# A two-layer encoder step on one core: gain before the first projection, norm after it, and another order of the stick-breaking steps

### What is the reference?

```python
def rms_norm(x, g):
    y = xf * lax.rsqrt(jnp.mean(xf * xf, axis=-1, keepdims=True) + EPS)
    return (y * g).astype(x.dtype)

def stick_breaking(q, k, v, q_pos, k_pos):
    z = jnp.einsum('bqhd,bkhd->bhqk', q, k) * (D_HEAD ** -0.5)
    mask = k_pos[None, :] < q_pos[:, None]
    log_stay = jnp.where(mask, jax.nn.log_sigmoid(-z), 0.0)
    csum = jnp.cumsum(log_stay, axis=-1)
    after = csum[..., -1:] - csum
    w = jnp.where(mask, jnp.exp(jax.nn.log_sigmoid(z) + after), 0.0)
    return jnp.einsum('bhqk,bkhd->bqhd', w, v)

def even_mixer(h, w_in, gq, gk, gb, ws, bs, w_out, ...):      # h = rms_norm(x, norm_mix_g[0])
    q, k, v, u, vb = split_cols(h @ w_in, EVEN_SPLITS)        # 5 x 512 columns
    q, k = rms_norm(q per head, gq), rms_norm(k per head, gk)
    att = stick_breaking(q, k, v, ...)                        # prompt; sample with 512 cached keys
    vb = rms_norm(jax.nn.gelu(vb), gb)
    gated = spatial_gate(jax.nn.gelu(u), vb, ws, bs, ...)
    return jnp.concatenate([att, gated], axis=-1) @ w_out

# x += mixer(rms_norm(x)); x += square(relu(rms_norm(x) @ w1)) @ w2; layer 1 has another mixer
```

### What does the change do?

Four things change. The gain's vector and the first unit of weights are asked for by ACT's queue before anything else of ACT. The first projection takes the two parts of x times the gain instead of those of the normalised x; the spreading of the reciprocal roots moves into the first tile of the product, ahead of its sixth part of eight. Each tile of the projection is multiplied by `rstd` as DVE reads it out of PSUM; before, ACT read the tiles out, with the gelu where there is one, and now ACT takes the gelu from SBUF in place. In the stick-breaking stage TensorE takes the `tri` sums ahead of the scores, DVE the subtraction ahead of the clamp and the maximum, and ACT the last exponential ahead of the first.

```diff
-        def gemm_tile(pe, j, slot, nk, wcol, wstep, m, rhs, dj2=0, blk=None):
+        def gemm_tile(pe, j, slot, nk, wcol, wstep, m, rhs, dj2=0, blk=None, between=None):
 
             if j >= 2:
                 pe.wait_ge(set_free[j % 2], j // 2 + dj2)
             out = psz(j)
             for k in range(nk):
+                if between is not None and k == 5:
+                    between()
                 if blk is not None:
                     tile_ready(pe, blk, k)
...
             act.wait_ge(xss_done, NTT)
-            act.activation(xss[:, 1, :], xss[:, 0, :], ACT.Sqrt, bias=eps[:, 0:1], scale=1.0 / D).then_inc(xss_done, 1)
+            act.wait_ge(xT_ready, NTT)
+            act.wait_ge(vmix, 16)
+            for k in range(KT):
+                act.activation(h[:, k, 0, :], xT[:, k, :], ACT.Copy, scale=gv[:, G_MIX + k:G_MIX + k + 1]).then_inc(hi_done, 1)
+                if k == 3:
+                    act.activation(xss[:, 1, :], xss[:, 0, :], ACT.Sqrt, bias=eps[:, 0:1],
+                                   scale=1.0 / D).then_inc(xss_done, 1)
+            act.dma_start(spill, xT[:, :, :].rearrange("p k n -> p (k n)")).then_inc(spilled, 16)
+            act.wait_ge(job_done, J_N0 + 1)
+            act.activation(tri3(rstd[:, :]), psz(J_N0), ACT.Copy).then_inc(set_free[J_N0 % 2], 1)
+
+        def dve_x_lo(dve, ch):
+            for k in range(KT):
+                dve.wait_ge(hi_done, k + 1)
+                dve.scalar_tensor_tensor(h[:, k, 1, :], xT[:, k, :], gv[:, G_MIX + k:G_MIX + k + 1],
+                                         h[:, k, 0, :].bitcast(F32), ALU.mult, ALU.subtract).then_inc(h_ready, 1)
+                if k == 4:
+                    dve_x_diag(dve, ch)
 
         def dve_x_diag(dve, ch):
...
         def act_norm(act, n):
             j = NJOB[n]
-            if n == 0:
-                act.wait_ge(xT_ready, NTT)
-                act.dma_start(spill, xT[:, :, :].rearrange("p k n -> p (k n)")).then_inc(spilled, 16)
-                act.wait_ge(job_done, j + 1)
-                act.activation(tri3(rstd[:, :]), psz(j), ACT.Copy).then_inc(set_free[j % 2], 1)
-            else:
-                for k in range(KT):
-                    x_tile_ready(act, n, k)
-                    act.activation(sq[:, k, :], xT[:, k, :], ACT.Square).then_inc(sq_done, 1)
-                act.dma_start(spill, xT[:, :, :].rearrange("p k n -> p (k n)")).then_inc(spilled, 16)
-                act.wait_ge(job_done, j + 1)
-                act.activation(tri3(rstd[:, :]), psz(j), ACT.Sqrt, bias=eps[:, 0:1],
-                               scale=1.0 / D).then_inc(set_free[j % 2], 1)
             for k in range(KT):
-                act.wait_ge(hf_done, 4 * n + k + 1)
+                x_tile_ready(act, n, k)
+                act.activation(sq[:, k, :], xT[:, k, :], ACT.Square).then_inc(sq_done, 1)
+            act.dma_start(spill, xT[:, :, :].rearrange("p k n -> p (k n)")).then_inc(spilled, 16)
+            act.wait_ge(job_done, j + 1)
+            act.activation(tri3(rstd[:, :]), psz(j), ACT.Sqrt, bias=eps[:, 0:1],
+                           scale=1.0 / D).then_inc(set_free[j % 2], 1)
+            for k in range(KT):
+                act.wait_ge(hf_done, k + 1)
...
-        def dve_spatial(dve, ch):
-            for i in range(NTT):
+        def dve_vb_read(dve, items):
+            for i in items:
                 _, m = tok(i)
                 dve.wait_ge(vb_turned, i + 1)
                 dve.tensor_copy(vb_tile(i, m), PS[0:m, 6 + i % 2, :]).then_inc(vb_read, 1)
+
+        def dve_ws(dve):
             dve.wait_ge(ws_t, 1)
             dve.tensor_copy(wsT[:, :, :], PS[:, 6, :].rearrange("p (g q) -> p g q", g=4)).then_inc(ws_rd, 1)
             dve.wait_ge(ws_t, 2)
             dve.tensor_copy(wsb[:, :, :], PS[:, 7, :].rearrange("p (g q) -> p g q", g=4)).then_inc(ws_rd, 1)
             dve.wait_ge(ws_rd, 2)
-
             dve.memset(wsT[64:128, :, 0:64], 0.0).then_inc(ws_rd, 1)
-            evacuated(dve, J_EIN + 7)
-            evacuated(dve, J_EIN + 8)
-            for i in range(NTT):
+
+        def dve_spatial(dve, items):
+            dve.wait_ge(g_done, 8)
+            for i in items:
                 c0, m = tok(i)
                 dve.wait_ge(sg_done, i + 1)
...
-                              blk=0 if n == t == 0 else None)
+                              blk=0 if n == t == 0 else None, between=(lambda: pe_x_spread(pe)) if n == t == 0 else None)
...
+        g_done = sem("g_done")
+
         def act_even_proj(act):
-            def tiles(n, s, func=ACT.Copy):
+            def gelu(n0, s):
                 for t in range(2):
-                    j = J_EIN + E_UNITS[n] + t
-                    act.wait_ge(job_done, j + 1)
-                    act.activation(tri3(Z[:, s + t, :]), psz(j), func).then_inc(set_free[j % 2], 1)
-
-            tiles(0, EVB, ACT.Gelu_apprx_tanh)
-            tiles(1, EVB + 2, ACT.Gelu_apprx_tanh)
-            evacuated(act, J_EIN + 2)
-            evacuated(act, J_EIN + 3)
+                    evacuated(act, J_EIN + n0 + t)
+                    act.activation(Z[:, s + t, :], Z[:, s + t, :], ACT.Gelu_apprx_tanh).then_inc(g_done, 1)
+
+            gelu(0, EVB)
+            gelu(2, EVB + 2)
+            act.wait_ge(g_done, 4)
             act_squares(act, EVB, EK, 4)
-            tiles(2, EU, ACT.Gelu_apprx_tanh)
+            gelu(4, EU)
             j = J_EIN + E_SVB
             act.wait_ge(job_done, j + 1)
             act.activation(tri3(r_q), psz(j), ACT.Sqrt, bias=eps[:, 0:1], scale=1.0 / 512).then_inc(set_free[j % 2], 1)
-            tiles(3, EU + 2, ACT.Gelu_apprx_tanh)
-            tiles(4, EQ)
-            tiles(5, EQ + 2)
+            gelu(7, EU + 2)
             evacuated(act, J_EIN + 11)
             evacuated(act, J_EIN + 12)
             act.wait_ge(vb_turned, NTT)
             act_squares(act, EQ, EVB, 4)
-            tiles(6, EK)
             act_root(act, r_q, J_EIN + E_SQ, 4)
-            tiles(7, EK + 2)
             evacuated(act, J_EIN + 16)
             evacuated(act, J_EIN + 17)
             act_squares(act, EK, EVB, 4)
-            act.wait_ge(sg_rd, 2 * NTT)
-            tiles(8, EV)
             act_root(act, r_k, J_EIN + E_SK, 4)
-            tiles(9, EV + 2)
 
         def dve_even_proj(dve, ch):
             ch.link(dve.tensor_scalar(gv[:, G_QA:G_QA + 1], gv[:, G_QA:G_QA + 1], HD ** -0.5, None, ALU.mult))
+            evacuated(dve, J_N0)
+            dve.wait_ge(spilled, 16)
+
+            def out(j, s):
+
+                j += J_EIN
+                dve.wait_ge(job_done, j + 1)
+                dve.tensor_tensor(tri3(Z[:, s, :]), psz(j), tri3(rstd[:, :]), ALU.mult)\
+                   .then_inc(set_free[j % 2], 1)
+
+            for t in range(4):
+                out(t, EVB + t)
+            out(4, EU)
+            out(5, EU + 1)
             evacuated(dve, J_EIN + E_SVB)
             ch.link(dve.reciprocal(r_q, r_q))
             for t in range(4):
                 dve.scalar_tensor_tensor(Z[:, EVB + t, :], Z[:, EVB + t, :], gv[:, G_VB + t:G_VB + t + 1],
                                          r_q, ALU.mult, ALU.mult).then_inc(zn, 1)
-            dve_spatial(dve, ch)
+            out(7, EU + 2)
+            out(8, EU + 3)
+            out(9, EQ)
+            dve_vb_read(dve, range(0, 3))
+            out(10, EQ + 1)
+            dve_vb_read(dve, range(3, 6))
+            out(11, EQ + 2)
+            dve_vb_read(dve, range(6, 9))
+            out(12, EQ + 3)
+            dve_ws(dve)
+            out(13, EK)
+            dve_spatial(dve, range(0, 5))
+            out(14, EK + 1)
+            dve_spatial(dve, range(5, 9))
             dve_recip(dve, r_q, J_EIN + E_SQ, 4)
+            out(16, EK + 2)
+            out(17, EK + 3)
             dve_scale(dve, EQ, G_QA, J_EIN + E_RQ, 4)
+            out(22, EV)
+            out(23, EV + 1)
             dve_spread4(dve, ch, spread4e)
             dve_recip(dve, r_k, J_EIN + E_SK, 4)
+            out(25, EV + 2)
+            out(26, EV + 3)
             dve_scale(dve, EK, G_KA, J_EIN + E_RK, 4)
...
             for it in range(NS + 4):
-                if it < NS:
-                    if it >= 2:
-                        pe.wait_ge(a_sp, it - 1)
-                    if it < NP:
-                        pe_z(pe, it)
-                    else:
-                        pe_sample_z(pe, it)
                 s = it - 3
                 if 0 <= s < NS:
                     m, c0, c1 = area(s)
...
                             mm = pe.matmul(PS[:, 4 + e, c0:c1], tri_r[0:m, :], spr[s % 3][0:m, i, e, c0:c1],
                                            start=(first(s) and i == 0), stop=True, skip_group_check=True)
                     mm.then_inc(a_s, 1)
+                if it < NS:
+                    if it >= 2:
+                        pe.wait_ge(a_sp, it - 1)
+                    if it < NP:
+                        pe_z(pe, it)
+                    else:
+                        pe_sample_z(pe, it)
```

(47 more changed lines are left out.)

### What did one profiled run look like?

One profiled execution on the slowest core, in us unless ns is written; L12 is line 12 of the kernel. 1 busy time (PEld: TensorE's weight loads), 2 busy tenths in 40 slices (PEclk: granted clock), 3 DMA queues, 4 the chain that ended last, 5 costly groups with the idle time before them and its releaser, 6 DMA issues.

```text
span 2865.2 us, 38334 instructions
## 1 busy us (share of the span) xinstructions
PE 2677.9 (93%) x16253; PEld 2458.3 (86%) x16253; DVE 1211.8 (42%) x1559; ACT 681.7 (24%) x938; POOL 1176.5 (41%) x973
## 2 busy tenths in 40 slices
PE   5999988899999999999979996799999999999998
PEld 4998744479999999999966996567999999999998
DVE  4113255543433333333354999465343333333334
ACT  3111266632110101010123871255120101010100
POOL 4332255524444434343425234473443434343431
PEclk7999988889999999999999998899999999999999
DMA  4101210011111111111112010300111111111101
GB/s 169 60 30 46 86 34 1 1 61 45 45 44 44 44 44 44 47 44 51 38 65 67 30 44 30 40 25 23 69 45 45 44 47 45 50 43 48 44 30 61
DMA packets 96240, 134.03 MB, mean 47 GB/s; under 512 B 17393, under 2 KB 81969, under 8 KB 95634
## 3 DMA queue, kind: packets, MB, share of 16 engines
q1 hardware_dynamic: 95570, 115.41, 12.7%
q10 hardware_dynamic: 576, 17.30, 1.5%
HBM read 113.16 MB, written 18.73 MB: 46 GB/s over the span
## 4 chain that ended last, share of the span: by engine, by line
PE 74%; DVE 12%; ACT 6%; issue 4%; POOL 2%; SPq 1%; DMA 0%; another core or an unknown queue 0%; DVEq 0%; POOLq 0%; ACTq 0%
PE PS L256 61%; ACT reach L1200 3%; PE PS L842 2%; PE PS L1142 1%; PE PS L854 1%; PE PS L1169 1%; DVE xT L344 1%; DVE rbuf L333 1%; PE PS L1111 1%; ACT rbuf L313 1%; ACT hid L315 1%; DVE sp L924 1%; DVE zs L929 1%; DVE score L1270 1%; DVE reach L1298 1%
## 5 line engine op out<-in xcount | busy, mean ns | idle before, releaser
L1635 POOL TENSOR_TENSOR w_sp<-stage,ones 128x512 fp32r<-128x512 f32 x372 | 393.8, 1090 | 1405.9 <-PE PS L256 1349.9
L256 PE MATMUL PS<-h,w_sp 128*128 128x352 f32 (+1 forms) x5256 | 875.5, 326 | 53.3 <-POOL w_sp L1639 22.9
L256 PEld LDWEIGHTS PS<-h,w_sp 128*128 128x128 f32 (+1 forms) x5256 | 857.5, 190 | 64.1 <-issue 25.3
L256 PE MATMUL PS<-hid,w_sp 128*128 128x352 f32 x4608 | 756.5, 324 | 19.6 <-DVE xT L344 19.6
L256 PEld LDWEIGHTS PS<-hid,w_sp 128*128 128x128 f32 x4608 | 743.5, 188 | 28.3 <-DVE xT L344 28.3
L256 PE MATMUL PS<-hz,w_sp 128*128 128x352 f32 x3456 | 567.7, 323 | 0.0
L256 PEld LDWEIGHTS PS<-hz,w_sp 128*128 128x128 f32 x3456 | 558.7, 188 | 0.0
L1639 POOL TENSOR_TENSOR w_sp<-stage,w_sp 128x512 fp32r<-128x512 f32 x372 | 523.3, 1437 | 0.0
L344 DVE TENSOR_TENSOR xT<-PS,xT 128x1056 f32<-128x1056 f32 x256 | 318.8, 1255 | 336.3 <-PE PS L256 336.3
L313 ACT ACTIVATE rbuf<-rbuf 128x1056 f32<-128x1056 f32 x64 | 69.8, 1090 | 1259.2 <-DVE rbuf L333 1259.2
L333 DVE SCALAR_TENSOR_TENSOR rbuf<-PS,rstd 128x1056 f32<-128x1056 f32 x64 | 80.5, 1258 | 505.3 <-PE PS L256 505.2
(11 more groups left out here) (256 smaller groups left out, 1930.6 us busy)
## 6 DMA issues: line engine op xcount, KB each, us to landing
stage<-in_w_ffn SPq DMA_DIRECT2D x64, 1024.0 KB, 5.1
stage<-in_w_in_even SPq DMA_DIRECT2D x10, 1024.0 KB, 5.0
stage<-in_w_in_odd SPq DMA_DIRECT2D x10, 1024.0 KB, 5.0
x_spill<-xT ACTq DMA_DIRECT2D x2, 4224.0 KB, 11.7
xT<-x_spill ACTq DMA_DIRECT2D x2, 4224.0 KB, 13.6
xtok<-in_x_prompt SPq DMA_DIRECT2D x8, 512.0 KB, 7.6
stage<-in_w_out_even SPq DMA_DIRECT2D x4, 1024.0 KB, 9.0
stage<-in_w_out_odd SPq DMA_DIRECT2D x4, 1024.0 KB, 13.3
```

Of the source, the lines that this page charges most:

```text
L256: mm = pe.matmul(out[0:m, c, :], lhs, rhs(k, b)[:, c * CH:(c + 1) * CH], start=(k == 0 and n == 0), stop=(k == nk - 1 and n == 2))
L1635: pool.tensor_tensor(w_sp[:, s, 0, q:q + 512], stage[:, s, q:q + 512], ones[:, 0:1].to_broadcast([P, 512]), ALU.mult).then_inc(w_hi_done, 1)
```

### How long did it take before?

| what | us |
|---|---|
| time, median of 3 (2862.89 to 2864.86) | 2863.28 |
| profiled execution: time | 2866.98 |
| profiled execution: span | 2865.2 |
| TensorE (PE) busy in the span | 2677.9 |
| VectorE (DVE) | 1211.8 |
| GpSimd (POOL) | 1176.5 |
| ScalarE (ACT) | 681.7 |
| mean of an ACT pass over a 128 x 1056 tile in SBUF (L313) | 1.09 |
| mean of a DVE pass over a 128 x 1056 tile from PSUM (L333) | 1.26 |

### What did the forecast say?

Both changed stages were taken to bound the end, since the matrix work follows them in order. 2863.3 - 22 (head) + 4 (rest of projection) - 36 (stick-breaking) is 2809 us; with new waits 2813, range 2795 to 2838 us.

### Faster or slower?

Change in run time: -2.3%.

The changed kernel takes 2799.39 us (median of 4, 2797.36 to 2802.03) against 2864.07 us for the kernel before (4 runs): a ratio of 0.977, with a 95% interval of 0.9753 to 0.9787. The profiled execution has a span of 2798.1 us, 67.1 us less than before.

A forecast was written before the change was run, and what follows sets the result against it.

The forecast's parts named there:

- the stick-breaking stage: Twelve-step periods: subtraction first and scores between tri and ctri cover ctri's wait; 58 us becomes 49, 36 us over four periods.
- strongest case against: Stick-breaking scores wait for the older maximum, periods stretch 5 us, the start gains only 10; 2877 us, chance of slower 0.03.
- The head: Kernel start through the first projection's first tile: early weights and x times gain end it near 42, not 64.4: 22 us gained.
- the spreading of the norm: At the first projection: this work, 3.89 us, was expected to move into the product.
- The rest of the projection: Projection after its first tile: DVE empties every tile ahead of awaited reads, some 0.8 us at five or six places: 4 us lost.
- new waits: Allowance over the whole kernel for waits the change might add, raising the forecast from 2809 to 2813 us.

### Why was the prediction right, and where it was off?

**The main cause.** With the stick-breaking order put back and all else as changed, the kernel took 2849.46 us, against 2799.39 with the whole change and 2864.07 before it: 50 of the 64.7 us gained come from the order of the stick-breaking steps, and the rest from the projection's start. In a period of twelve stick-breaking steps TensorE's idle time fell from 10.1 to 3.8 us and its busy time from 47.9 to 42.4 us, four times over.

**The direction and the mechanism of the stick-breaking stage were right.** The prediction said that the `ctri` products wait for DVE's subtraction because it stands behind the clamp and the maximum of newer steps, and that subtraction first on DVE and scores between `tri` and `ctri` on TensorE would cover the wait. That wait went from 17.0 us in two periods to nothing. Neither half does it alone. With TensorE's order put back the scores waited 21.1 us in two periods for the maximum, and the kernel took 2871.09 us. With DVE's put back `ctri` waited 37.3 us in two periods, and it took 2935.6 us. Both (one run each) are slower than the 2849.46 us with nothing reordered: this loop passes through two queues, and with one queue alone reordered it became longer. Scores that wait for the older maximum were the prediction's strongest case against; they were seen only with TensorE's order put back, and in the changed kernel the scores waited 0.8 us in two periods.

**The size of that step was the largest miss: 36 us forecast, 51.6 us measured.** The prediction took TensorE's 47.91 busy us of a period as fixed and put the period at 49 us, about one more. The period came out at 46.2 us, under the busy time that it started from. The error was to carry over a busy time that was measured at a granted clock of 0.88. In the kernel before, the same scores took 1.13 us at full clock and 2.08 us at half of it. The first came behind a gap of 0.71 us on TensorE, the second behind one of 1.69 us, after which the clock went from 1.00 to 0.50 within the `ctri` products (between 454.4 and 454.9 us). TensorE's timeline, and the windows of the two score products with their clock, in the kernel before:

```profile
448.27 0.96 PE L842 MATMUL PS<-spr,ctri_r 128*128 128x384 f32 x4 [0.71 <-DVE zs L929]
...
449.16 1.13 PE L854 MATMUL PS<-Z 64*128 64x512 f32 x4
...
453.90 1.48 PE L842 MATMUL PS<-spr,ctri_r 128*128 128x512 f32 x4 [1.69 <-DVE zs L929]
455.32 2.08 PE L854 MATMUL PS<-Z 64*128 64x512 f32 x4
```

```profile
449.16:450.29 1.13, 1.13 (x6) 0.37 (x5) 0.00 (x0) 0.89 (x2) 1.13 (x1) 1.00 0.00 0
455.32:457.30 1.98, 1.98 (x5) 0.50 (x4) 0.00 (x0) 0.30 (x1) 0.99 (x1) 0.50 0.02 4
```

Full clock is 2.4 GHz and half of it 1.2 GHz. With most of the idle time gone the clock of a period is 1.00, and 47.91 us times 0.88 is 42.2 us, close to what TensorE was then busy (42.36). The other orders bear this out: in twelve periods of six kernels (before, changed, all three orders put back, and each one alone) the busy time ran from 42.3 to 61.3 us, but busy time times clock only from 41.7 to 44.4. So about half of the 11.8 us that a period became shorter is idle time (6.2 us) and half busy time that went with the clock (5.6 us). No run held the clock apart from the waits, so the split rests on these rows. The Trainium skill, "TensorE: Matmul & The Clock Gate", Part 1, describes the clock as throttled by default and released by activity; the two rows above agree, at 1.00 behind the shorter gap and 0.50 behind the longer one.

**ACT's order was left out of the sum.** The prediction spoke of ACT only as a limit that might come to bind. With ACT's order alone put back the kernel took 2822.66 us, 23 us more than with the whole change: the product with v, which stands ahead of `ctri` on TensorE, then waited 12.3 us in two periods for its exponential. In the changed kernel it waits 0.0 us.

**The head: 22 us forecast, 16.6 us measured.** The prediction let the product begin near 24 us; it began at 32.63 us, and the first tile, for which 18 us were allowed, was read 15.5 us later, at 48.12. The term that was mis-sized is the arrival and the splitting of the first weights. They were asked for at 1.34 us, and GpSimd's split began at 18.57 us and lasted 14.0 us. In the kernel before with this one request moved to the start, the split began at 11.51 us and lasted 9.0 us. There ACT's queue carried the weights alone; in the changed kernel the gain's vector, 8 KB in 2048 pieces of 4 bytes, is asked for ahead of them in the same queue. That it holds the weights up is what this pair of traces suggests; a kernel with the two requests swapped wasn't run. The longer split goes with DVE's passes over the tiles at the same time, which slowed as well: the eight passes that make the low parts took 1.90 us in the mean, against 1.25 us for the first four of them where GpSimd was idle, in the changed kernel with late weights (5.01 us for four). The Trainium skill, "SBUF — State Buffer", Who interferes with whom, says that a DVE instruction with two SBUF inputs contends with a GpSimd instruction that reads SBUF; these durations agree. The other terms were about right: x came 1.4 us later (3 forecast), and the spreading of the norm took 1.94 us inside the product instead of 3.89.

What each half of the head is worth: with the weights late again the first tile was read 6.5 us later, and in the kernel before with early weights alone the second tile was read 6.7 us earlier. The remaining 10 us of the 16.6 belong to the rest of the change at the head, and not surely to the place of the norm alone: in the kernel before, `rstd` was ready at 25.75 us, but the normalising passes began only at 30.70, as they waited for all the vector loads:

```profile
24.70 1.05 ACT L437 ACTIVATE rstd<-PS 128x1056 f32<-128x1056 f32 x1 [6.12 <-PE PS L428]
...
30.70 2.54 DVE L469 SCALAR_TENSOR_TENSOR hnf<-xT,gv,rstd 128x1056 f32<-128x1056 f32 x2 [9.99 <-DMA gv<-in_gk_c]
```

The change waits there for the gain's vector alone. That may be worth up to 5 of the 10 us; no run took it apart from the gain ahead of the product and the norm behind it.

**The rest of the projection: 4 us lost by forecast, 2.5 us measured.** DVE now reads the tiles ahead of the gate's values, and the transposes that wait for these reads idle 3.2 us instead of 1.0. The step was right and its size a little high.

**The sum.** Forecast 22 - 4 + 36 = 54, less 4 us for new waits; measured 16.6 - 2.5 + 51.6 + 1.4 = 67.1 us of span. The head's miss of 5 us and the stage's of 16 us partly cancelled, and that is why 2799.39 us lies inside the range of 2795 to 2838 us, 4 us above its lower end: with the head as forecast and the rest as measured it would have been some 2794 us. Part of that is luck.

### What carries over to other kernels?

Where two engines hand a value to and fro in program order, write down the loop through both queues and move the waiting pieces on all of them together: here undoing either TensorE's or DVE's order alone was slower than undoing everything, and undoing ACT's alone gave back 23 of the 50 us. When a change closes gaps on TensorE, don't carry its busy time over from a stretch with a lowered clock; scale it by the granted clock of the stretch first (47.91 us at 0.88 became 42.36 at 1.00). When a load is asked for early, look at what shares its queue and at which engine must treat it on arrival: here the weights asked for at 1.34 us could be used only at 32.6 us.

### What did the runs show of the hardware?

On the whole the clock was lower in the orders in which TensorE idled more. Means over two periods of twelve steps each (us):

| kernel | period | TensorE idle | TensorE busy | granted clock |
|---|---|---|---|---|
| changed | 46.2 | 3.9 | 42.4 | 1.00 |
| changed, ACT's order put back | 51.7 | 7.6 | 44.1 | 0.95 |
| changed, all three orders put back | 57.4 | 10.1 | 47.3 | 0.90 |
| before | 58.1 | 10.1 | 48.0 | 0.88 |
| changed, TensorE's order put back | 63.2 | 13.1 | 50.1 | 0.86 |
| changed, DVE's order put back | 80.8 | 22.7 | 58.1 | 0.75 |

Single periods scatter: with all three orders put back one period had a clock of 0.85 at 9.1 us idle and the next 0.94 at 11.0 us. Between the kernel before and the changed one 6.2 us less idle time in a period went with a period 11.8 us shorter, so a wait on TensorE cost more than its own length here.

DVE's nine small products that build the diagonal tiles (128x128, one input from SBUF and a scalar) took 10.02 us in the changed kernel, while GpSimd split weights, against 1.85 us in the kernel before with GpSimd idle; in the changed kernel with the weights asked for late again they took 5.05 us, the first five 1.07 us, almost all of it with GpSimd idle, and the other four 4.06 us, behind the start of GpSimd's split at 26.57 us. Timeline lines of the kernel before and after:

```profile
18.86 1.85 DVE L422 TENSOR_SCALAR diag<-ident,xss 128x128 f32<-128x128 f32 x9
```

```profile
30.39 10.02 DVE L442 TENSOR_SCALAR diag<-ident,xss 128x128 f32<-128x128 f32 x9
```
